# Pairing prompt units with key pages one for one, and where the first quad's value steps stand

### Which function is being tuned?

```python
def diff_scores_values(q, qpos, k, v, kpos, slopes, lam):
    s = jnp.einsum('bqhcd,bkhcd->bhcqk', q, k).astype(jnp.float32) * (HEAD_DIM ** -0.5)
    dist = (qpos[:, None] - kpos[None, :]).astype(jnp.float32)
    bias = -slopes[:, None, None] * dist
    s = jnp.where(dist >= 0, s + bias[None, :, None], NEG)
    p = jax.nn.softmax(s, axis=-1)
    a = p[:, :, 0] - lam * p[:, :, 1]
    return jnp.einsum('bhqk,bkhe->bqhe', a.astype(v.dtype), v)
```

### What was edited?

Every half step of a key unit now has a prompt unit until the prompt units are used up, so that they end with the sixteenth key unit in place of the twenty-fourth. The first quad's nine value steps follow key units 20 to 28, one each; before, six followed units 26 to 31, and three stood after the last unit, around the turning of the last pair's weights. The prompt's rows are turned at units 27 to 30, as before.

```diff
-        PROMPT_PAGES = 3 * len(UNITS) // 2
-        FIRST_VALUES = PROMPT_PAGES // 2 + 2
-        FIRST_O = FIRST_VALUES + 1
+        PROMPT_PAGES = len(UNITS)
+        FIRST_VALUES = 2 * NPAGE + LAG + 2
+        FIRST_O = 3 * NPAGE + LAG + 1
...
         def prompt_at(page):
 
-            if page >= PROMPT_PAGES:
-                return len(UNITS) + page - PROMPT_PAGES
-            return 2 * (page // 3) + page % 3 if page % 3 < 2 else None
+            return page
...
-                if 0 <= n - FIRST_VALUES < 6:
+                if 0 <= n - FIRST_VALUES < NPAGE + 1:
                     values_step(0, n - FIRST_VALUES)
...
-            values_step(0, 6)
             pair_turned(3)
-            for p in range(7, NPAGE + 1):
-                values_step(0, p)
```

### Where does the old version spend its time?

One profiled execution on the slowest core, in us unless ns is written; L12 is line 12 of the kernel. 1 busy time (PEld: TensorE's weight loads), 2 busy tenths in 40 slices (PEclk: granted clock), 3 DMA queues, 4 the chain that ended last, 5 costly groups with the idle time before them and its releaser, 6 DMA issues.

```text
span 1285.6 us, 15053 instructions
## 1 busy us (share of the span) xinstructions
PE 1142.5 (89%) x5470; PEld 666.5 (52%) x5470; DVE 481.4 (37%) x1124; ACT 280.7 (22%) x743; POOL 160.3 (12%) x169
## 2 busy tenths in 40 slices
PE   4999989989999971999998999989899899999870
PEld 4888554454444431874586666645333544444430
DVE  3799931252212216001102777662212532221116
ACT  4004543110101112100101665642101200110102
POOL 0100320000210003000011110012320012200003
PEclk9999999979999995999999999988899899999995
DMA  9703480074999976200231555479985949999815
GB/s 310 263 1 87 105 298 20 29 273 154 301 376 379 380 271 230 106 1 33 102 101 64 197 168 197 150 286 381 380 330 180 347 129 299 375 381 378 317 51 208
DMA packets 139877, 277.55 MB, mean 216 GB/s; under 512 B 7415, under 2 KB 85656, under 8 KB 139782
## 3 DMA queue, kind: packets, MB, share of 16 engines
q1 hardware_dynamic: 117590, 198.36, 45.7%
q0 software_dynamic: 17312, 60.32, 12.7%
q10 hardware_dynamic: 4896, 17.83, 3.5%
HBM read 241.94 MB, written 35.41 MB: 216 GB/s over the span
## 4 chain that ended last, share of the span: by engine, by line
PE 76%; DMA 8%; DVE 6%; ACT 3%; issue 3%; SPq 2%; POOL 0%; POOLq 0%; ACTq 0%; DVEq 0%
PE banks L1213 19%; PE banks L1269 15%; PE banks L1289 7%; PE banks L1169 4%; PE banks L634 4%; PE banks L441 4%; PE banks L524 4%; DMA ring<-in_moe_w_down 3%; PE banks L604 2%; DMA work<-in_cache_k 2%; PE banks L1807 2%; SPq L1681 2%; PE banks L1259 2%; PE banks L534 1%; DMA work<-y_rows,slot_i 1%
## 5 line engine op out<-in xcount | busy, mean ns | idle before, releaser
L1269 PE MATMUL banks<-ring,work 128*128 128x512 f32 x512 | 225.7, 594 | 8.7 <-DVE work L1531 6.1
L1213 PE MATMUL banks<-xT,ring 128*128 128x272 f32 x768 | 179.4, 394 | 0.8 <-DVE xT L1138 0.8
L1269 PEld LDWEIGHTS banks<-ring,work 128*128 128x128 f32 x512 | 96.8, 190 | 131.3 <-issue 124.9
L1213 PEld LDWEIGHTS banks<-xT,ring 128*128 128x128 f32 x768 | 145.4, 191 | 30.1 <-DVE xT L1138 1.0
L1531 DVE TENSOR_TENSOR work<-banks,par 128x512 f32<-128x512 f32 x64 | 41.2, 685 | 212.0 <-PE banks L1259 212.0
L1289 PE MATMUL banks<-ring,work 128*128 128x512 f32 x256 | 115.6, 594 | 2.0 <-ACT work L1357 2.0
L2000 DVE SCALAR_TENSOR_TENSOR xhat<-work,par,xhat 128x512 f32<-128x512 f32 x120 | 91.1, 809 | 1.6
L1750 POOL DMA_INDIRECT work<-rows,tokrow x32 | 30.8, 964 | 413.2 <-PE banks L1259 241.5
L1289 PEld LDWEIGHTS banks<-ring,work 128*128 128x128 f32 x256 | 46.2, 191 | 48.7 <-issue 45.8
L524 PE MATMUL banks<-con,work 128*128 128x128 f32 x352 | 51.4, 289 | 12.0 <-DMA work<-in_cache_k 6.5
L1351 ACT ACTIVATE work<-banks 128x256 f32<-128x256 f32 x32 | 12.3, 384 | 225.1 <-PE banks L1269 225.1
(11 more groups left out here) (273 smaller groups left out, 1356.8 us busy)
## 6 DMA issues: line engine op xcount, KB each, us to landing
ring<-in_moe_w_gate SPq DMA_DIRECT2D x34, 1024.0 KB, 11.3
ring<-in_moe_w_up SPq DMA_DIRECT2D x34, 1024.0 KB, 14.9
ring<-in_moe_w_down SPq DMA_DIRECT2D x34, 1024.0 KB, 14.3
ring<-in_cache_v POOLq DMA_DIRECT2D x56, 512.0 KB, 9.4
work<-in_cache_k SPq DMA_DIRECT2D x44, 512.0 KB, 4.4
y_rows<-work ACTq DMA_DIRECT2D x34, 512.0 KB, 7.0
ring<-in_cache_k SPq DMA_DIRECT2D x20, 512.0 KB, 4.8
ring<-in_conv_w_pw SPq DMA_DIRECT2D x8, 1024.0 KB, 13.4
```

The source lines that it names most:

```text
L1213: mm = pe.matmul(ps[b + c][:, 0:HTOK], w, x[:, k, HTOK * c:HTOK * c + HTOK], start=(k == 0), stop=(k == KD - 1))
L1269: mm = pe.matmul(ps[2 + par_][:, :], xgT[:, k, :], gu[:, k, :], start=(k == 0), stop=(k == KD - 1))
```

### How long did it take before?

| | |
|---|---|
| median of 3 runs | 1285.34 us (1282.92 to 1290.26) |
| profiled execution | 1287.24 us, span 1285.6 us |
| granted TensorE clock, mean | 0.952 |
| TensorE busy | 1142.5 us (89%) |
| VectorE busy | 481.4 us |
| ScalarE busy | 280.7 us |
| mean DMA rate over the span | 216 GB/s |

### What happened to the run time?

Slower: a run takes 1.2% more time than it did.

The changed kernel took 1303.21 us (median of 4 runs, 1301.56 to 1305.99) against 1286.06 us before (4 runs): ratio 1.0116, 95% interval 1.0084 to 1.0148. It is slower by some 15 us. The ratios in this document are worked out over the fast runs of both kernels and can differ by up to 0.2% from the quotient of the two medians, which is 1.0133 here.

A forecast was written before the change was run, and what follows sets the result against it. It took TensorE and VectorE's chain to bind until the prompt units end near 835 us, then DMA: 88 us to 923, plus 2 to 4. Against the projection's 920.43 start, about 5 us later gave 1290 us, range 1277 to 1302.

The forecast's parts named there:

- Slower, through key loads that leave the part with free bandwidth: Key loads move from beside the prompt units into the saturated stretch behind them; slower by over 0.5% had chance 0.43.
- The prompt part would end near 835 us, 13 us sooner: Attention until the prompt units end: a head saves about 1.6 us, so the end comes near 835, not 848.
- The second part as 33 MB at 374 GB/s, 88 us, plus 2 to 4: Prompt units' end to output projection: 29 MB plus 4 MB of later values, 88 us; lull and last softmax add 2 to 4.
- The value wait of 3.5 us goes: Before the projection: TensorE's 3.50 us wait for values vanishes, as the first quad's nine steps precede the last key unit.
- The projection's shift, about 5 us, is the kernel's: From the output projection on, TensorE is dense as before, so its later start, about 5 us, is the whole kernel's loss.
- The way to the other side: Prompt units bound by TensorE alone end near 822, projection about 10 us earlier, 1275 us; faster by over 0.5% had 0.22.

### Why was the prediction right in direction and short in size?

In what follows a prompt unit is the attention of one head for 128 queries of the prompt, a key unit the turning and scoring of 1 MB of cached keys, and the second part the stretch from the end of the prompt units to the output projection.

Main cause: the denser pairing moved eight key units, 8 MB of key loads, from a stretch where the DMA engines have room (159 to 188 GB/s) to the second part, where they move 314 GB/s on average and 408 at the height. There TensorE's waits for key pages rose from 4.7 to 12.2 us. With the pairing alone the kernel was as slow as with the whole change (1.0132 times the kernel before, the whole change 1.0116), with the value steps alone moved ahead by one unit it didn't change (0.998), and with exactly those 8 MB of loads left out the waits for keys were 4.8 us again and the ratio 1.0031. A smaller part, 2.4 us, is TensorE's idle time beside the prompt units, which then wait on VectorE and ScalarE.

Point by point:

- *Slower, through key loads that leave the part with free bandwidth*: right. The forecast was 1290 us with a range of 1277 to 1302. The median of 1303.2 lies 1.2 us above the range; by the ratio the kernel before's 1286.06 us become 1301.0, just inside.
- *The prompt part would end near 835 us, 13 us sooner*: mis-sized. It ended at 828.2, and its length fell by 24.8 us, from 151.1 to 126.3. The forecast held that VectorE's chain would let a head gain only 1.6 us, though TensorE would lose 26 us of work. That work fell by 27.2 us (115.1 in place of 142.3), and a head gained some 3: GpSimd's bias rows, one a head, came 14.8 us apart on average in place of 17.6, and TensorE was idle for just 11.2 us of the part.
- *The second part as 33 MB at 374 GB/s, 88 us, plus 2 to 4*: this step failed most. The bytes were right (32.3 MB, 102.9 us at 314 GB/s), the rate wasn't. The sum took the DMA engines as busy throughout, with a short lull, and 374 GB/s, the mean of a stretch, as their full rate. They ran at 408 GB/s from 858 to 888 us and at 160 from 898 to 918, because GpSimd issued no value load from 885.65 to 923.47: the next one in its program goes to a place that comes free only with the last key unit, and the loads for three other places, free by 903.4, stand behind it. So the part is bound by the loads first and by TensorE (19.3 of 20 us busy) then, one after the other.
- These two errors have opposite signs: the prompt part ended 7 us sooner than forecast, the second part took 11 to 13 us longer. That the time came so near to the range is in part luck.
- *The value wait of 3.5 us goes*: right, but the steps that filled the wait for the last pair's softmax went too, and that rose from 1.5 to 3.2 us.
- *The projection's shift, about 5 us, is the kernel's*: too small. The projection started 10.7 us later, 9.0 of them between the first prompt scores and the projection and 1.7 ahead of the attention. A further 3.6 us came behind its start, 1.4 of them in the first two products of the projection, which run at a lower clock, and most of the rest around the router, which chooses the experts; the change doesn't explain that.
- *The way to the other side, a prompt part bound by TensorE alone, which would have given 1275 us*: its premise came nearly true (24.8 us shorter, where it needs 26) and won nothing, since TensorE does the same work in the second part instead: 82.6 us in place of 55.2.

What stays open: how much of the second part's loss is the bytes themselves, how much the order in which they may come, and how much the six key buffers. Four prompt units for five pages cost 1.0133 with a pause of 30 us in the value loads and 1.0056 without it, so the order counts. And with the pairing alone TensorE waited 3.1 us for key pages between 860 and 880 us, while no value load was issued and the engines moved 262 GB/s: there the values beside the keys were not the reason, and the turn-around of the six buffers is the likely one, argued and not shown. No run had more buffers, or another order of the value loads. And the 4 us that remain with the 8 MB left out were not taken apart by a run of their own; the 2.4 us of idle time in the prompt part is what the trace shows of them.

### What carries over to other kernels?

Where an engine does the same work before and after, count its idle time by stage, not its speed in one: a part that gets 25 us shorter may only have handed its work on. In the kernel before, TensorE waited just 2.0 us for key pages in all of the prompt part; the 8 MB that left it cost some 11 us in the second part. So before packing such work closer, ask where its loads will go, and whether the next stage has a free rate or is full. And take a stage's transfer time not as bytes over the peak rate but from when each load may be issued: here one load for a buffer that is freed late, first in its queue, held back loads for three free buffers and left the engines at 160 GB/s in a stage that was short of bandwidth 10 us before.

### What did the runs show of the hardware?

In places TensorE ran at the lower of its clocks behind a short wait. Ahead of the projection, in the changed kernel, then in the kernel before (timeline of TensorE):

```profile
927.17 3.67 PE L585 MATMUL banks<-small,xT 128*128 128x64 f32 x16 [3.17 <-DVE small L900]
930.77 0.42 PE L586 MATMUL banks<-small,xT 128*32 128x64 f32 x2
931.13 15.42 PE L632 MATMUL banks<-ring,xhat 128*128 128x512 f32 x32
```

```profile
908.80 2.00 PE L587 MATMUL banks<-small,xT 128*128 128x64 f32 x16 [1.47 <-DVE small L905]
```

After 3.17 us of waiting the same sixteen products took 3.67 us, after 1.47 us they took 2.00, which is nearly the two to one of the levels 1.2 and 2.4 GHz; and the first 32 products behind them took 15.42 us where the kernel before needs 14.00. In the changed kernel the granted clock is 0.76 of full from 923 to 931 us, around the wait, and 0.98 from there to 1000. The kernel before paid at another place: behind its wait of 3.50 us for values a value step took 3.64 us, where such a step takes 1.90 when none of this stands ahead of it, and the granted clock was 0.62 from 912 to 921. The Trainium skill, "TensorE: Matmul & The Clock Gate", section on the HAM clock gate, puts it so: "the default state is throttled, and activity releases the throttle." The traces agree: the clock is low about these waits and comes back in the dense work of the projection.

Key pages of 512 KB land later with value loads beside them. Issues, with size and median us from issue to landing, in the changed kernel from 703 to 828 us (beside the prompt units, no value loads), then from 825 to 931 us:

```profile
work<-in_cache_k SPq DMA_DIRECT2D x25, 512.0 KB, 4.2
ring<-in_cache_k SPq DMA_DIRECT2D x12, 512.0 KB, 4.0
```

```profile
work<-in_cache_k SPq DMA_DIRECT2D x18, 512.0 KB, 6.9
ring<-in_cache_k SPq DMA_DIRECT2D x8, 512.0 KB, 8.0
```

The engines moved 160 GB/s on average in the first window and 309 in the second. In the kernel with the pairing alone, from 845 to 885 us, at 244 GB/s and with no value load issued, the medians were 5.2 and 4.8 us. The Trainium skill, "DMA: Bandwidth & Descriptors", section on queues, rings and completion order, states that each DMA engine takes turns between the queues that have work for it. The trace agrees so far: the key pages, which TensorE waits for, are slowed beside the value queue and not put ahead of it.
